# Rope scores of the page loop on GpSimd instead of TensorE, and a part of the inner rows split earlier

**Trace summary.** How to read it: one execution, slowest core, us unless ns; L and a number is a source line. 1 busy time by engine, 2 the same in 40 slices (tenths; PEclk the granted TensorE clock), 3 DMA queues, 4 the chain that set the end, 5 groups by cost and what they waited for, 6 DMA issues and landing times. The chain is left out here.

```text
span 1560.3 us, 28897 instructions
## 1 busy us (share of the span) xinstructions
PE 1466.3 (94%) x10382; PEld 1232.8 (79%) x10382; DVE 836.7 (54%) x1668; ACT 643.0 (41%) x1657; POOL 167.9 (11%) x227
## 2 busy tenths in 40 slices
PE   5999988899999999999999869998879999998998
PEld 5898954787778787878787648776559999997998
DVE  6486857565656565656565533667752322333221
ACT  5245426455555554555555430324233333333211
POOL 0000011020202020202020202252000000000000
PEclk9999969999999999999999968999899999998999
DMA  7122198232213131313131050428043323221331
GB/s 246 27 79 61 46 7 19 81 98 78 83 54 86 52 93 48 90 51 92 47 90 39 1 203 21 168 76 296 1 110 95 94 81 108 81 81 45 100 106 46
DMA packets 207648, 127.90 MB, mean 82 GB/s; under 512 B 66301, under 2 KB 193142, under 8 KB 207518
## 3 DMA queue, kind: packets, MB, share of 16 engines
q1 hardware_dynamic: 207526, 126.38, 32.6%
HBM read 120.05 MB, written 6.37 MB: 81 GB/s over the span
## 5 line engine op out<-in xcount | busy, mean ns | idle before, releaser
L1572 PE MATMUL bank<-keys_high,turned 128*128 128x512 f32 x1024 | 356.1, 408 | 1.4 <-DVE turned L1986 1.4
L1757 ACT ACTIVATE arena<-bank 128x512 f32<-128x512 f32 x256 | 153.0, 598 | 254.9 <-PE bank L1572 254.7
L1572 PEld LDWEIGHTS bank<-keys_high,turned 128*128 128x128 f32 x1024 | 192.6, 188 | 53.2 <-issue 4.1
L1986 DVE TENSOR_TENSOR turned<-bank,turned 128x256 fp32r<-128x256 f32 x258 | 109.2, 423 | 217.7 <-ACT turned L1750 217.2
L1572 PE MATMUL bank<-keys_low,turned 128*128 128x512 f32 x512 | 202.0, 395 | 0.0
L1992 DVE TENSOR_REDUCE arena<-arena 128x4 f32<-128x512 f32 x256 | 172.9, 676 | 0.0
L2814 PE MATMUL bank<-h_high,ffn_high 128*128 128x260 f32 x704 | 142.6, 284 | 3.0 <-DVE h_low L2872 3.0
L2814 PE MATMUL bank<-h_low,ffn_high 128*128 128x260 f32 x704 | 142.9, 285 | 0.0
L2814 PE MATMUL bank<-h_high,ffn_low 128*128 128x260 f32 x704 | 142.2, 284 | 0.0
L2814 PEld LDWEIGHTS bank<-h_high,ffn_high 128*128 128x128 f32 x704 | 109.3, 190 | 3.1 <-issue 3.1
L1572 PEld LDWEIGHTS bank<-keys_low,turned 128*128 128x128 f32 x512 | 96.6, 189 | 16.9
(11 more groups left out here) (533 smaller groups left out, 2942.8 us busy)
## 6 DMA issues: line engine op xcount, KB each, us to landing
arena<-in_cache_mla_ckv SPq DMA_DIRECT2D x256, 128.0 KB, 2.0
arena<-in_ffn_w_gate SPq DMA_DIRECT2D x22, 512.0 KB, 4.0
arena<-in_ffn_w_up SPq DMA_DIRECT2D x22, 512.0 KB, 5.3
arena<-in_ffn_w_down SPq DMA_DIRECT2D x16, 704.0 KB, 4.7
arena<-in_w_in SPq DMA_DIRECT2D x16, 512.0 KB, 3.8
arena<-in_cache_mla_kpe SPq DMA_DIRECT2D x256, 32.0 KB, 1.8
arena<-in_x_prompt SPq DMA_DIRECT2D x8, 512.0 KB, 7.0
arena<-in_w_mix_out SPq DMA_DIRECT2D x2, 2048.0 KB, 11.6
```

Of the source, the lines that this page charges most:

```text
L1572: last = nc.tensor.matmul(bank[2 + n % 2][:], t[:, (2 * part + k) * P:(2 * part + k + 1) * P], w[wpart][:, k, :], start=(m == 0), stop=(m ...
L1757: nc.scalar.activation(square[n % 2], keys[:], ACT.Square)
L1986: nc.vector.tensor_tensor(t[:, KL:2 * KL], bank[n % 2][:, 0:KL], t[:, 0:KL].bitcast(F32), ALU.subtract).then_inc(p_e, 1)
```

**Timings so far.**

| | before |
|---|---|
| time, median of 3 | 1561.32 us |
| time of the profiled execution | 1562.14 us |
| its span in the profile | 1560.3 us |
| TensorE busy with products (PE) | 1466.3 us, 94% |
| TensorE loads (PEld) | 1232.8 us, 79% |
| VectorE (DVE) | 836.7 us, 54% |
| ScalarE (ACT) | 643.0 us, 41% |
| GpSimd (POOL) | 167.9 us, 11% |
| mean granted clock of TensorE | 0.964 |

**Task.**

```python
def mla_keys(c, p):
    k_nope = jnp.einsum('bsc,chd->bshd', c, mla_up(p)[..., :QK_NOPE])
    return rms_norm(k_nope, p['mla_kn_nope_g'])

def mla_scores(q_nope, q_pe, k_nope, k_pe):
    s = jnp.einsum('bqhd,bkhd->bhqk', q_nope, k_nope).astype(F32) \
        + jnp.einsum('bqhr,bkr->bhqk', q_pe, k_pe).astype(F32)
    return s * MLA_SCALE
...
def mla_sample_attention(q_nope, q_pe, c_new, kpe_new, ckv_pool, kpe_pool, page_table, p):
...
    def page_step(carry, phys):
        c_blk = ckv_pool[phys]
        kp_blk = kpe_pool[phys]
        s = mla_scores(q_nope, q_pe, mla_keys(c_blk, p), kp_blk)
        return update(carry, s, c_blk), None
...
    carry, _ = lax.scan(page_step, init, page_table.T)
...
def swiglu(h, p):
    return (jax.nn.silu(h @ p['ffn_w_gate']) * (h @ p['ffn_w_up'])) @ p['ffn_w_down']
```

**Patch.** In the page loop the transpose of the rope keys, its copy on ScalarE and the rope product on TensorE are gone. GpSimd multiplies the loaded rope rows of four pages by the rope queries, spread over all partitions, adds halves twice, and VectorE sums the last 16 numbers of each score, at fixed pages (`SLOT_ROPE`). To spread the queries TensorE does four more products a sequence and ScalarE copies them; the two DMAs that built the pairs of queries are gone. The rope rows have one buffer instead of two, so a group of pages is loaded only when the products of the same group of the sequence before are done. On ScalarE the rounded copy of page n + 2 now goes ahead of the squares of page n. GpSimd's last step for the next keys stands behind the last two groups of rope scores. In the feed-forward the first 12 of the 22 inner chunks are split inside the gate and up loop, into buffers of their own, and the down projection splits only the other 10 at its start.

```diff
 
     A_C = 10500
     cpage = [at(A_C + (1 - r) * 8192, PAGES, KL) for r in range(2)]
-    kpage = [at(A_C + 16384 + r * 2048, PAGES, RO) for r in range(2)]
+    kpage = at(A_C + 16384, PAGES, RO)
...
-    def load_pages(sp, i, r, groups=GROUPS_C):
+    def load_pages(sp, i, r, groups=GROUPS_C, rope_of=None):
 
         for g in groups:
+            if rope_of is not None:
+                sp.wait_ge(rope_mul, rope_of + (g + 1))
             for n in range(g * GROUP, (g + 1) * GROUP):
                 phys = sp.value_load(table[0:1, bass.ds(i * (2 * PAGES) + (r * PAGES + n), 1)], min_val=0,
                                      max_val=io["cache_mla_ckv"].shape[1] - 1)
                 sp.dma_start(cpage[r][:, n, :], io["cache_mla_ckv"][0, bass.ds(phys, 1), :, :].rearrange("a p c -> (a p) c")).then_inc(c_in[r][g], 16)
-                sp.dma_start(kpage[r][:, n, :], io["cache_mla_kpe"][0, bass.ds(phys, 1), :, :].rearrange("a p c -> (a p) c")).then_inc(c_in[r][g], 16)
+                sp.dma_start(kpage[:, n, :], io["cache_mla_kpe"][0, bass.ds(phys, 1), :, :].rearrange("a p c -> (a p) c")).then_inc(c_in[r][g], 16)
...
-    kturn = [at(A_L + n * 128, 128) for n in range(2)]
+    qrope = [at(a, H, RO) for a in (A_L, A_C + 18432)]
+    rope_prod = at(A_C + 18688, GROUP * H, RO)
+    rope_part = [at(A_C + 19712 + n * 256, GROUP * H, RO // 4) for n in range(2)]
+    rope_score = at(A_C + 20224, PAGES, H)
...
-            sp.wait_ge(p_w, 1)
-            sp.dma_start(qpair[0:RO, :, 0, :], qps).then_inc(pair_in, 16)
-            sp.dma_start(qpair[RO:P, :, 1, :], qps).then_inc(pair_in, 16)
-            sp.wait_ge(pair_in, 32)
...
                 nc.tensor.matmul(bank[6][:, 32:64], ones[0:1, :], qgain[0:1, :], start=True, stop=True).then_inc(h_len, 1)
             if n == 2:
                 pe.wait_ge(h_u, 3)
-                nc.tensor.transpose(bank[7][0:NB * H, 0:HD], uw, ident).then_inc(h_turned, 1)
+                nc.tensor.transpose(bank[7][0:NB * H, 0:HD], uw, ident)
+                nc.tensor.transpose(bank[7][0:NB * H, HD:HD + RO], qps, ident[0:RO, 0:RO]).then_inc(h_turned, 1)
+            if n == AT_ROPE:
+                pe.wait_ge(f_ln, 2 * H)
+                for h in range(H):
+                    last = nc.tensor.matmul(bank[6][:, h * RO:(h + 1) * RO], pick4[:, h:h + 1].broadcast_to([NB * H, P]), qprow, start=True, stop=True)
+                last.then_inc(k_rope, 1)
             if n == 4:
                 pe.wait_ge(k_mask, 1)
...
             if n == 5:
                 act.wait_ge(k_row, 1)
                 nc.scalar.activation(wrow, bank[6][:], ACT.Copy).then_inc(k_taken, 1)
+            if n == AT_ROPE + 1:
+                act.wait_ge(k_rope, 1)
+                nc.scalar.activation(qrope[0].rearrange("p h w -> p (h w)"), bank[6][:, 0:H * RO], ACT.Copy)
             if n == 11:
...
+    ROPE_AHEAD = 6
+    SLOT_ROPE = (9, 11, 13, 15, 19, 21, 25, 29)
...
             load_pages(sp, 0, 0, GROUPS_C[1:])
-            load_pages(sp, 0, 1)
-            with sp.Fori(1, NB // 2) as i:
+            load_pages(sp, 0, 1, rope_of=0)
+            for i in range(1, NB // 2):
                 for r in range(2):
 
                     sp.wait_ge(b_pv, 2 * i + (r - 1))
-                    load_pages(sp, i, r)
+                    load_pages(sp, i, r, rope_of=i * (2 * ROPE_GROUPS) + (r - 1) * ROPE_GROUPS)
...
                 nc.tensor.transpose(bank[0][:, P:2 * P], cpage[r][:, n, P:2 * P], ident).then_inc(p_t, 1)
                 if taken is not None:
                     pe.wait_ge(p_e, taken)
-                nc.tensor.transpose(bank[1][:, 2 * P:3 * P], kpage[r][:, n:n + 2, :].rearrange("p n w -> p (n w)"), ident)
                 nc.tensor.transpose(bank[1][:, 0:P], cpage[r][:, n + 1, 0:P], ident)
                 nc.tensor.transpose(bank[1][:, P:2 * P], cpage[r][:, n + 1, P:2 * P], ident).then_inc(p_t, 1)
 
...
                 turn_pages(r, n, g)
-
-            def rope_scores(i, r, n):
-
-                pe.wait_ge(p_kt, i * PAGES + (r * (PAGES // 2) + n // 2 + 1))
-                if n == 0:
-                    pe.wait_ge(p_cur, 2 * i + (r + 1))
-                    pe.wait_ge(w_rowt, 2 * i + (r + 1))
-                nc.tensor.matmul(bank[4 + r][:, n * H:(n + 2) * H], kturn[n // 2 % 2], qpcur[r], start=True, stop=True)
 
             def page_products(i, r, n):
                 g = i * (2 * PAGES) + (r * PAGES + n)
...
+                    pe.wait_ge(w_rowt, m)
                 for n in range(lo, hi):
...
                 if b:
                     pe.wait_ge(b_lat, b)
                 for h in range(H):
-                    last = nc.tensor.matmul(bank[4 + q][:, h * HD:(h + 1) * HD], pick4[:, h:h + 1].broadcast_to([NB * H, P]), urow, start=True, stop=True)
+                    nc.tensor.matmul(bank[4 + q][:, h * HD:(h + 1) * HD], pick4[:, h:h + 1].broadcast_to([NB * H, P]), urow, start=True, stop=True)
+                for h in range(H):
+                    last = nc.tensor.matmul(bank[5 - q][:, h * RO:(h + 1) * RO], pick4[:, h:h + 1].broadcast_to([NB * H, P]), qprow, start=True, stop=True)
                 last.then_inc(w_row, 1)
 
             def gdn(p, c):
@@ -1688,7 +1695,6 @@
                     for p in range(PAGES // 2):
                         n = 2 * p
                         page_products(i, r, n)
-                        rope_scores(i, r, n)
                         turn_next(i, r, n + 2)
                         for part in (n - SLOT_PV, n - SLOT_PV + 1):
                             if b and 0 <= part < PV_PARTS:
...
 
-            def take_rope(g, p):
-
-                act.wait_ge(p_t, g + 2)
-                nc.scalar.activation(kturn[p % 2], bank[1][:, 2 * P:3 * P], ACT.Copy).then_inc(p_kt, 1)
-
             def take_high(g, n):
 
                 act.wait_ge(p_t, g + 1)
+                if g >= 2:
+                    act.wait_ge(p_k, g - 1)
                 nc.scalar.activation(turned[n % 2][:, 0:KL], bank[n % 2][:, 0:KL], ACT.Copy).then_inc(p_h, 1)
 
             def squares(i, r, n):
...
 
                 if n == 2 * B_ROW:
                     act.wait_ge(w_row, b + 2)
+                    act.wait_ge(rope_mul, b * ROPE_GROUPS)
+                    nc.scalar.activation(qrope[1 - r].rearrange("p h w -> p (h w)"), bank[4 + r][:, 0:H * RO], ACT.Copy)
                     nc.scalar.activation(wrow, bank[5 - r][:], ACT.Copy).then_inc(w_rowt, 1)
                 if n == SLOT_HIGH:
                     act.wait_ge(w_rawd, 2 * b + 4)
...
 
             act.sem_inc(p_q, CREDIT)
             take_high(0, 0)
-            take_rope(0, 0)
             take_high(1, 1)
             for i in range(NB // 2):
                 for r in range(2):
                     b = 2 * i + r
                     for n in range(PAGES):
                         g = i * (2 * PAGES) + (r * PAGES + n)
+                        take_high(g + 2, n)
                         squares(i, r, n)
-                        take_high(g + 2, n)
-                        if n % 2 == 0:
-                            take_rope(g + 2, n // 2 + 1)
                         gdn(n, b)
                         next_keys(n, r, b)
@@ -1843,6 +1845,25 @@
                 pool.wait_ge(refine, 6 * c + 6)
                 nc.gpsimd.tensor_tensor(dg, row(eye2, P, 2, CH), col(t, P, 2, CH), ALU.mult).then_inc(g_on, 1)
 
+            def rope_scores(b, r, g):
+
+                k = b * ROPE_GROUPS + g
+                pool.wait_ge(c_in[r][g], (b // 2 + 1) * 32 * GROUP)
+                if g == 0:
+                    pool.wait_ge(w_rowt, b + 1)
+                if k:
+                    pool.wait_ge(rope_half, k)
+                p4 = rope_prod.rearrange("p (n h) w -> p n h w", h=H)
+                for h in range(H):
+                    last = nc.gpsimd.tensor_tensor(p4[:, :, h, :], kpage[:, g * GROUP:(g + 1) * GROUP, :], row(qrope[r][:, h, :], P, GROUP, RO), ALU.mult)
+                last.then_inc(rope_mul, 1)
+                pool.wait_ge(rope_mul, k + 1)
+                nc.gpsimd.tensor_tensor(rope_prod[:, :, 0:32], rope_prod[:, :, 0:32], rope_prod[:, :, 32:64], ALU.add).then_inc(rope_add, 1)
+                pool.wait_ge(rope_add, k + 1)
+                if k >= 2:
+                    pool.wait_ge(rope_sum, k - 1)
+                nc.gpsimd.tensor_tensor(rope_part[k % 2], rope_prod[:, :, 0:16], rope_prod[:, :, 16:32], ALU.add).then_inc(rope_half, 1)
+
             def next_keys(b, n):
 
                 nc.gpsimd.tensor_copy(pick4, pick[:, :, bass.ds(b + 1, 1)].rearrange("p h b -> p (h b)")).then_inc(w_mask, 1)
...
                     nc.gpsimd.tensor_tensor(w_raw[n][:, k, :], w_raw[n][:, k, :], wm[:, k, :], ALU.add).then_inc(w_rawd, 1)
+
+            def next_keys_low(b, n):
+
                 constant_wait(pool)
                 pool.wait_ge(w_highd, b + 3)
                 nc.gpsimd.tensor_tensor(w_low[n][:], w_raw[n].rearrange("p k w -> p (k w)"), w_high[n][:].bitcast(F32), ALU.subtract).then_inc(w_ready, 1)
...
 
```

(140 more changed lines are left out.)

**Forecast.** The prediction took TensorE to set the page loop's pace, its loads almost without a gap; 47 + 6 + 6 - 6 - 7 - 2 = 44 us gained, 1561 to about 1517 us. It predicted 1515 us, 8 in 10 between 1502 and 1537.

**Outcome.** The edit cost 1.4% of the run time.

The kernel after the change takes 1584.84 us (median of 4, 1584.16 to 1585.20), against 1561.69 us before (median of 4): 1.0143 times as long, 95% interval 1.0125 to 1.0162. The forecast of 1515 us, faster, was wrong in its direction.

A forecast was written before the change was run, and what follows sets the result against it.

The forecast's parts named there:

- the price of that place: GpSimd's first group ahead of the maximum over partitions: maximum 2 to 3 us later, 1 us a sequence reaching TensorE, 7 us.
- TensorE's gain: Page loop: rope score's load 0.26 us and rope keys' turn 0.11 us go, 0.37 us for each of 128 pairs, 47 us.
- the prediction's terms without GpSimd's: Whole kernel: gains of 47 us on TensorE, 6 at the second turn, 6 at the down projection, less 6 for spreading queries.
- The earlier rounded copy: Second turn's load in the page loop: with ScalarE's shorter queue, removes most of 7.3 us idle, say 6 us.
- The down projection: Start of the down projection: twelve inner chunks already split, so most of its 7.5 us wait goes, say 6 us.
- The spread query row: TensorE in the page loop: four products, about eight short loads at 0.11 us, cost 0.9 us a sequence, 6 us in all.
- Contention: Page loop: VectorE's eight more sums a sequence and GpSimd and VectorE slowing one another may cost 2 us more.
- The rival named in the prediction: Page loop: 8 us groups delay keys, VectorE waits 8 us a sequence; maximum's 7 us doubled; 1575 us; slower overall 0.06.

**Why the prediction was wrong.**

**The main cause.** The change made the kernel 1.43% slower because it put the first group of GpSimd's rope products, 5.6 us, between the key lengths and the maximum over partitions in GpSimd's queue. The maximum starts about 6.2 us behind the last ordinary operation, whether its input comes early or late in that time, so it came later by the whole group. VectorE takes it at a fixed page and stood for it (39.5 us in all instead of 11.7), and TensorE stood for VectorE. The same group had also slowed VectorE's products a little earlier, so that TensorE stood a first time, 2.7 us a sequence; its clock fell to 0.50 behind this first stand, in six of seven sequences before the longer one began. The fourth and fifth of the 16 page pairs of a sequence took 52.8 us more over the seven sequences that take a maximum, and all the rest of the kernel only 30.5 us less. Against the kernel with the groups left out, TensorE's loads stood 24 us more at the products behind the maximum (29.2 instead of 5.2) and 13 us more at the first stand (18.9 instead of 6.0); that leaves about 16 us, which go, by estimate, mostly with the lower clock. The price of the place was shown by adding work of one group's size to the kernel before: ahead of the maximum 1611.3 us, behind it 1563.4 us, against 1563.45 us without it.

**The step that failed** was the price of that place. The prediction saw the group stand ahead of the maximum, took the 6 us of idle time before the maximum for slack in which a 4 us group partly fits, forecast a maximum 2 to 3 us late, and let 1 us a sequence, 7 us in all, reach TensorE. The idle time wasn't slack but belonged to the maximum: it begins when the operation ahead of it ends (590.02 to 596.25 us before, 607.64 to 613.98 after) and can't be filled. The profile before held the sign: that idle time was put down to "issue" and not to VectorE, which delivers the input, and it was 5.8 to 6.3 us in all eight cases. The input came 4.5 us after its start in the case above before the change, and 0.6 us after. About 53 us came in place of these 7, the first stand included. The Trainium skill, in GPSIMD Engine Reference, section Instruction dispatch, says that the first call to a freshly loaded GpSimd kernel pays about 6 us (5.95 us measured) without an instruction in the profile. The trace agrees in the size, 6.2 and 6.3 us with nothing recorded in them; that code is loaded ahead of each maximum isn't shown by it.

**TensorE's gain was real, but taken too large.** The prediction priced the rope product and the turn at 0.37 us a pair, 47 us in all. The pairs became 0.30 us shorter. The load of the next transpose now stands directly behind the last key product of a pair, where the rope product's load stood, and the load after it follows in 0.23 us instead of 0.15: 0.08 of the rope load's 0.26 us stayed. 128 pairs at 0.30 us are 38 us. Not even these came whole: with GpSimd's groups left out the loop was 21.0 us shorter, since the products that spread the query row took some 7 us, the fourth pair was some 0.5 us longer instead of shorter, and the eleventh took 1.6 us more in three sequences, in which the clock was 0.50 for about 3 us there. With GpSimd's groups and VectorE's sums left out, and all else of the change kept, the kernel took 1530.3 us, 33 us less than before, the down projection included; that is what the change had to give with this spacing, where the prediction's terms without GpSimd's come to 53 us.

**The earlier rounded copy** on ScalarE was to bring 6 us at TensorE's load for the second page of a pair. The load idled 7.3 us before and still 6.3 us with GpSimd's groups left out, so at most 1 us of it came; in the kernel after it is 19.2 us, by the first stand in pair 4. What the new order does by itself wasn't measured.

**The down projection** gained more than the 6 us forecast: from the last page pair to the end it is 662.2 us instead of 672.7, 10.5 us less, and 9.7 of them lie behind the last gate and up product. The first factor's idle time fell from 7.5 to 2.0 us, and over the last such product and the 60 us of the down projection behind it the mean granted clock is 1.00 where it was 0.92. Over all profiles, from its first product to the end it took 135.6 to 135.7 us in the three kernels with the early split and 142.4 to 144.0 in the four without.

**The spread query row** cost what was forecast: pair 11 is 0.6 us longer where others are 0.3 us shorter, 0.9 us a sequence.

**Contention** was put at 2 us in all and was larger: in the kernel after, VectorE's products on two SBUF operands took 904 ns instead of 482 (320 elements) and 1360 instead of 292 (128 elements), while its sums of 512 elements from one operand took 684 instead of 675, and 685 with the groups left out, so that isn't contention. The two-operand products fall just ahead of the wait for the maximum, where TensorE has its first stand of 2.71 us, 13 us in all above the kernel with the groups left out. In the kernel before, work of one group ahead of the maximum cost 48 us with real traffic and 37 us with next to none, but the second lasted 4.7 us and the first 5.6; between 4 and 10 us of the damage is contention there, by estimate, and the rest is the delay. How the 53 us of the kernel after divide between the two wasn't measured. The Trainium skill, in GPSIMD Engine Reference, section Specifications, states that GpSimd shares its SBUF interfaces with VectorE and contends with VectorE instructions of two SBUF inputs; the trace agrees, by the durations above.

**The rival named in the prediction**, 1575 us by groups of 8 us that come too late for VectorE's slots, came nearest to the time, by the wrong mechanism: a group takes 5.1 us in the middle of a sequence, and VectorE's sums waited for none. But GpSimd's queue is nearly full. With the maximum moved ahead of all groups, two more groups moved behind the next keys and VectorE's sums moved to later pages, the stall at the maximum went, another of 7.5 us a sequence came at the output norm, and the kernel took 1607.6 us. Whether any order of the eight groups brings the 33 us is open: the maximum moved ahead with all else kept wasn't run.

**What to carry to other kernels.**

Before work is put into an idle stretch of an engine, ask what the stretch is: idle time that the profile puts down to "issue", of the same length each time and ahead of one operation, may belong to that operation; here it did, and what was put ahead of it delayed it by its full length. Then follow the delayed result to the queue that waits for it at a fixed place, since all later work of that queue stands too, and here TensorE also paid with its clock for standing. To find such a place, add dummy work to the old kernel ahead of it and behind it: the difference of the two times is its price, here 48 us against none.

**What the runs showed of the hardware.**

- The maximum over partitions has 5.8 to 6.5 us of unrecorded time ahead of it in every trace here, which starts with the end of GpSimd's last ordinary operation. The next product on GpSimd comes 6.9 to 7.5 us behind it, as from 614.37 to 621.36 us after the change and from 601.46 to 608.64 us in the kernel with the extra work behind the maximum. A maximum between ordinary products thus takes some 13 us of GpSimd's queue. A small copy that followed the maximum in the kernel before was recorded 0.3 us behind its start; why it doesn't pay the way back stays open.
- TensorE's granted clock was 1.00 in pairs 4 and 5 of the fifth sequence before the change. After it, TensorE stood 2.7 us, worked again, and the clock was 0.50 from before 611 to after 620 us, through a second stand of 4.0 us and more than 5 us of work. In the two kernels with work added ahead of the maximum, where the first stand was shorter, it fell only once the stand for the maximum had begun.
- Three of seven sequences without the groups took 1.6 us more in pair 11 (7.7 instead of 6.1 us), with no added wait. In these three the clock was 0.50 for about 3 us in that pair, in the other four it stayed 1.00; what made it fall wasn't looked for.
